# Aligned operands, one table set for Ln and Exp, and a different seam between stages

**Profiler page.** The page is one execution under the profiler, slowest core; times in us unless marked ns, Lnnn a source line. Parts: engine busy times, 40 slices in busy tenths (PEclk is TensorE's granted clock), DMA queues, the critical chain, the costliest instruction groups (busy, mean ns, idle before and its releaser), DMA issues. The chain is left out here.

```text
span 2716.4 us, 43937 instructions
## 1 busy us (share of the span) xinstructions
PE 2533.1 (93%) x18596; PEld 1990.4 (73%) x18620; DVE 1560.7 (57%) x2233; ACT 975.8 (36%) x1454; POOL 319.5 (12%) x254
## 2 busy tenths in 40 slices
PE   6999999989999999999879897899989998999898
PEld 4888766668887666788658785688878766788786
DVE  5375378743653787555546566754455696654422
ACT  5223225542222245543544233433322423433321
POOL 1000030110000301200532220200003101100011
PEclk9999999999999999999889998999999998999999
DMA  4332223223332231222100003323334212223231
GB/s 148 94 93 93 95 94 136 70 90 95 98 94 95 94 136 65 80 100 85 64 6 4 3 4 125 116 94 98 117 142 179 65 54 70 86 93 97 93 110 49
DMA packets 56998, 239.45 MB, mean 88 GB/s; under 512 B 6560, under 2 KB 7328, under 8 KB 48224
## 3 DMA queue, kind: packets, MB, share of 16 engines
q1 hardware_dynamic: 56800, 236.61, 25.1%
HBM read 232.39 MB, written 4.19 MB: 87 GB/s over the span
## 5 line engine op out<-in xcount | busy, mean ns | idle before, releaser
L467 PE MATMUL banks<-h,head 128*128 128x512 f32 x1776 | 416.1, 390 | 0.0
L467 PEld LDWEIGHTS banks<-h,head 128*128 128x128 f32 x1776 | 332.9, 188 | 69.7
L467 PE MATMUL banks<-h,pin_pair 128*128 128x512 f32 x1488 | 354.3, 396 | 0.0
L467 PEld LDWEIGHTS banks<-h,pin_pair 128*128 128x128 f32 x1488 | 278.0, 188 | 66.8
L467 PE MATMUL banks<-h,ff_pair 128*128 128x512 f32 x1296 | 306.8, 395 | 0.0
L467 PEld LDWEIGHTS banks<-h,ff_pair 128*128 128x128 f32 x1296 | 243.4, 188 | 58.7
L3077 DVE TENSOR_TENSOR ff<-ff_c,ff 128x512 fp32r<-128x512 f32 x44 | 30.5, 692 | 212.9 <-ACT ff L3065 211.5
L454 DVE TENSOR_TENSOR head<-first,head 128x1024 fp32r<-128x1024 f32 x74 | 90.5, 1222 | 104.9 <-ACT head L447 104.9
L467 PE MATMUL banks<-h,pab_pair 128*128 128x512 f32 x504 | 116.2, 389 | 0.0
L447 ACT ACTIVATE head<-first 128x1024 fp32r<-128x1024 f32 x74 | 78.1, 1055 | 92.5 <-PE banks L467 92.5
L467 PEld LDWEIGHTS banks<-h,pab_pair 128*128 128x128 f32 x504 | 94.5, 188 | 19.6
(11 more groups left out here) (582 smaller groups left out, 4916.1 us busy)
## 6 DMA issues: line engine op xcount, KB each, us to landing
first<-in_w_in SPq DMA_DIRECT2D x64, 512.0 KB, 3.5
first<-in_ffn_up SPq DMA_DIRECT2D x56, 512.0 KB, 3.7
dn_raw<-in_ffn_down SPq DMA_DIRECT2D x16, 1408.0 KB, 6.7
dil_ring<-in_ada_w SPq DMA_DIRECT2D x20, 1024.0 KB, 7.0
pin_raw<-in_w_in SPq DMA_DIRECT2D x32, 512.0 KB, 3.5
ff_raw<-in_ffn_up SPq DMA_DIRECT2D x28, 512.0 KB, 3.6
mla_ada_ring<-in_ada_w SPq DMA_DIRECT2D x12, 1024.0 KB, 9.7
first<-in_ab_in SPq DMA_DIRECT2D x22, 512.0 KB, 3.5
```

Of the source, the lines that this page charges most:

```text
L467: mm = nc.tensor.matmul(bank, w(a, k), x(b, k), start=k == 0 and i == 0, stop=k == kt - 1 and i == 2)
```

**Starting point.**

| what | value |
|---|---|
| time, median of 3 | 2718.95 us (2718.83 to 2721.77) |
| profiled execution | 2718.22 us, span 2716.4 us |
| PE busy | 2533.1 us, 93% of the span, 18596 instructions |
| DVE, ACT, POOL busy | 1560.7, 975.8, 319.5 us |
| mean granted TensorE clock | 0.97 of full speed |
| PE waits at L411 and L415 in the norm seams | 13.7 us in all |
| table loads of ACT at L131 (before the Exp of the root) | 8, 10.3 us together, 1283 ns each |
| table loads of ACT at L223, L1748, L2914 and L2918 | 7, 3, 1 and 1, 1283 ns each |
| POOL, folds of the squares into acc at L201 | 1.3 to 6.6 us each |

**Computes.**

```python
def rms_norm(x, g):
    xf = x.astype(jnp.float32)
    y = xf * lax.rsqrt(jnp.mean(xf * xf, axis=-1, keepdims=True) + EPS)
    return (y * g.astype(jnp.float32)).astype(x.dtype)
...
def first_block(x, norm_g, w_in, q_norm_g, kv_norm_g, w_uq, w_ukv, w_out, final_g):
...
    for layer in range(DEPTH):
        h = rms_norm(x, norm_g[layer])
        p = h @ w_in[layer]
        c_q, c_kv, k_r, gate_a, dil_qkv, gate_b = jnp.split(p, split_points, axis=-1)
        a = mla_attention(c_q, c_kv, k_r, q_norm_g[layer], kv_norm_g[layer],
                          w_uq[layer], w_ukv[layer], cos_m, sin_m) * jax.nn.silu(gate_a)
        b = dilated_attention(dil_qkv, cos_d, sin_d) * jax.nn.silu(gate_b)
        x = x + jnp.concatenate([a, b], axis=-1) @ w_out[layer]
    return rms_norm(x, final_g)
...
def _conv_ffn(h, w_up, conv_w, conv_b, w_down):
    u, v = jnp.split(h @ w_up, 2, axis=-1)
    u = _dwconv(u, conv_w, conv_b)
    return (jax.nn.silu(u) * v) @ w_down
...
def second_block(...):
...
    for l in range(DEPTH):
        j = l // 2
        shift, scale, gate = _adaln(c, ada_w[l, 0], ada_b[l, 0])
        h = _rmsnorm(x, norm_g[l, 0]) * (1.0 + scale) + shift
        if l % 2 == 0:
            p = h @ ab_w_in[j]
...
            mix = jnp.concatenate([y_a, y_b], axis=-1) @ ab_w_out[j]
        else:
            p = h @ cd_w_in[j]
            y_c = _fourier_mix(p[..., :C_WIDTH])
            y_d = _conformer_conv(p[..., C_WIDTH:], dconv_w[j], dconv_b[j],
                                  dconv_ln_g[j], dconv_ln_b[j])
            mix = jnp.concatenate([y_c, y_d], axis=-1) @ cd_w_out[j]
        x = x + gate * mix
        shift, scale, gate = _adaln(c, ada_w[l, 1], ada_b[l, 1])
        h = _rmsnorm(x, norm_g[l, 1]) * (1.0 + scale) + shift
        x = x + gate * _conv_ffn(h, ffn_w_up[l], ffn_conv_w[l], ffn_conv_b[l], ffn_w_down[l])
    return _rmsnorm(x, final_g)
```

**Modification.** It has five parts. Tensors that are operands of products start at multiples of 256 bytes (before, the shared stock started at a multiple of 32). ScalarE loads the table set that holds both Ln and Exp ahead of the norms, in the recurrent stages too. The norm's sum is started after one slice of products and ended after two, instead of after three. The shares of the shift are formed by GpSimd at the end of the output stage before, in a buffer of their own, and the load of the next stage's first tiles is issued earlier. At the seam of up and down projection the first down tile is rounded in the up stage, and the last hidden tile is gated, rounded and split behind the barrier; only the last slice of the first products waits for it. The same alignment is given to the buffers pin_pair, ff_pair, cd_pair, mla_ukv and the pair of pab, and all output projections that are followed by a norm are handed their shift.

```diff
+LINE = 256
...
+LN_EXP = "natural_log_exp_and_others"
...
-    def sum(self, pe, bank, chain=0, n=0):
-        self.nc.tensor.matmul(self.m.ps[:, bank], self.m.ones[:], self.m.acc[:, chain], start=True, stop=False)
+    def gathered(self, pe, bank, chain=0):
+        self.nc.tensor.matmul(self.m.ps[:, bank], self.m.ones[:], self.m.acc[:, chain], start=True, stop=False,
+                              skip_group_check=True)
+    def whole(self, pe, bank, chain=0, n=0):
         pe.wait_ge(self.squared, n + 1)
-        self.nc.tensor.matmul(self.m.ps[:, bank], self.m.ones[:], self.sq[:, chain], start=False, stop=True)\
+        self.nc.tensor.matmul(self.m.ps[:, bank], self.m.ones[:], self.sq[:, chain], start=False, stop=True,
+                              skip_group_check=True)\
             .then_inc(self.summed, 1)
...
+    def shares(self, pool, shift, place):
+        nc, m = self.nc, self.m
+        shift = shift.rearrange("p (k o) -> p k o", o=1).to_broadcast([P, KD, P])
+        nc.gpsimd.tensor_tensor(place, m.first[:, 0], shift, ALU.mult).then_inc(self.shared, 1)
+        for n, half in enumerate((4, 2, 1)):
+            pool.wait_ge(self.shared, n + 1)
+            to = place[:, 0:half] if half > 1 else m.share[:].rearrange("p (k w) -> p k w", k=1)
+            nc.gpsimd.tensor_tensor(to, place[:, 0:half], place[:, half:2 * half], ALU.add).then_inc(self.shared, 1)
     def table(self, act):
-        self.nc.scalar.activation(self.junk[:], self.m.eps[:], ACT.Ln).then_inc(self.tabled, 1)
+        self.nc.scalar.preload_act_table_set(LN_EXP)
...
-    def shares(self, pool):
-        if self.shift is None:
-            return
-        nc, m = self.nc, self.m
-        pool.wait_ge(self.summed, 2 if self.pair else 1)
-        share = m.acc[:].rearrange("p a b -> p (a b)").rearrange("p (k w) -> p k w", k=KD)
-        shift = self.shift.rearrange("p (k o) -> p k o", o=1).to_broadcast([P, KD, P])
-        nc.gpsimd.tensor_tensor(share, m.first[:, 0], shift, ALU.mult).then_inc(self.multiplied, 1)
-        for n, half in enumerate((4, 2, 1)):
-            pool.wait_ge(self.multiplied, n + 1)
-            nc.gpsimd.tensor_tensor(share[:, 0:half], share[:, 0:half], share[:, half:2 * half], ALU.add)\
-                .then_inc(self.multiplied, 1)
...
-            if k == 3:
-                if self.pair:
-                    self.sum(pe, 6, 1, 0)
-                    self.sum(pe, 7, 0, 1)
-                else:
-                    self.sum(pe, 7)
+            if k == 1:
+                self.gathered(pe, 6 if self.pair else 7, 1 if self.pair else 0)
+            if k == 2:
+                self.whole(pe, 6 if self.pair else 7, 1 if self.pair else 0, 0)
+            if k == 4 and self.pair:
+                self.gathered(pe, 7, 0)
+                self.whole(pe, 7, 0, 1)
...
-                pe.wait_ge(self.multiplied, 4)
-                nc.tensor.matmul(m.ps[:, 5, 0:1], m.acc[:, 0, 0:P], m.ones[:, 0:1], start=True, stop=True,
+                nc.tensor.matmul(m.ps[:, 5, 0:1], m.share[:], m.ones[:, 0:1], start=True, stop=True,
                                  skip_group_check=True).then_inc(self.shifted, 1)
...
-def products_by_half(nc, pe, bank, w, x, kt, t, rounded, split, high, low):
-    pe.wait_ge(rounded, t + 1)
+def products_by_half(nc, pe, bank, w, x, kt, t, rounded, split, high, low, since=0, ready=0):
+    if t >= ready:
+        pe.wait_ge(rounded, t + 1 - ready)
     for k in range(kt):
-        if high is not None:
-            pe.wait_ge(high, k + 1)
+        if high is not None and k >= since:
+            pe.wait_ge(high, k - since + 1)
         nc.tensor.matmul(bank, w(0, k), x(0, k), start=k == 0, stop=False)
     for k in range(kt):
-        if low is not None:
-            pe.wait_ge(low, k + 1)
+        if low is not None and k >= since:
+            pe.wait_ge(low, k - since + 1)
         nc.tensor.matmul(bank, w(0, k), x(1, k), start=False, stop=False)
...
-            pair = two_halves(c.enter_context(nc.sbuf_tensor(f"{name}_pair", [P, 2, 2, kt, P], F32R)))
+            raw = c.enter_context(nc.sbuf_tensor(f"{name}_raw", [P, 3, kt, P], F32))
+            ring = Ring([m.first[:, 0]] + [raw[:, i] for i in range(3)], sem, 1)
+            pair = two_halves(c.enter_context(nc.sbuf_tensor(f"{name}_pair", [P, 2, 2, kt, P], F32R, align_bytes=LINE)))
         else:
-            half = [m.shared(f"{name}_half{n}", n * kt * P, [P, kt, P], F32R) for n in range(3)]
-            own = c.enter_context(nc.sbuf_tensor(f"{name}_pair", [P, kt, P], F32R))
-            pair = [(half[0], half[1]), (own[:], half[2])]
-        parts = c.enter_context(nc.sbuf_tensor(f"{name}_parts", [P, 2, kt, T], F32R)) if whole else src
+            ring = Ring([down.raw, m.shared(f"{name}_raw", 0, [P, kt, P])], sem, 1, 0, 1)
+            low0, low1 = (m.shared(f"{name}_low{n}", (1 + n) * kt * P, [P, kt, P], F32R) for n in range(2))
+            high1 = c.enter_context(nc.sbuf_tensor(f"{name}_pair", [P, kt, P], F32R, align_bytes=LINE))
+            pair = [(down.high, low0), (high1[:], low1)]
+        parts = c.enter_context(nc.sbuf_tensor(f"{name}_parts", [P, 2, kt, T], F32R, align_bytes=LINE)) if whole else src
...
+            place = ada.ring[:, 0, 0:KD // 2].rearrange("p k (b w) -> p (k b) w", b=2) if not whole else \
+                c.enter_context(nc.sbuf_tensor(f"{name}_share", [P, KD, P], F32))[:]
...
+                    if whole and follow is not None and t == KD - 2:
                         sp.wait_ge(split, 5)
                         sp.dma_start(m.first[:], follow).then_inc(following, 16)
...
                 ahead.fold(pool)
+                if gain is not None:
+                    pool.wait_ge(following, 16)
+                    if not whole:
+                        pool.wait_ge(finished, 2)
+                    elif two is not None:
+                        pool.wait_ge(finished, two.steps)
+                    ahead.shares(pool, shift, place)
             @block.scalar
             def _(act):
-                for k in range(kt if whole else 1):
-                    if whole:
-                        nc.scalar.activation(parts[:, 0, k], src[:, k], ACT.Copy).then_inc(high, 1)
+                if not whole:
+                    down.last_upper(act, high)
...
-                    if t == KD - 1:
+                    if t == KD:
                         ahead.table(act)
-                    if t == KD and gain is not None:
-                        act.wait_ge(following, 16)
-                        ahead.head_upper(act)
+                        if gain is not None:
+                            act.wait_ge(following, 16)
+                            ahead.head_upper(act)
...
+                if not whole:
+                    down.last_join(dve)
+                    lower(nc, dve, ring, pair, rounded, split, 0)
+                    down.last_lower(dve, high, low)
...
+                    if gain is not None and t == KD:
+                        ahead.head_lower(dve)
...
-        m.stock_at = -(-nc.sbuf_base // 32) * 32
-        stock = sb("stock", [P, STOCK])
+        m.stock_at = -(-nc.sbuf_base // LINE) * LINE
+        c.enter_context(nc.sbuf_tensor("stock", [P, STOCK], F32, align_bytes=LINE))
...
                 nc.scalar.activation(rr[:, 12], rr[:, 12], ACT.Tanh).then_inc(tanhed, 1)
+                nc.scalar.preload_act_table_set(LN_EXP)
...
+class Down:
+    def __init__(self, nc, m, c, l, ff):
+        self.nc, self.m, self.ff = nc, m, ff
+        self.raw = c.enter_context(nc.sbuf_tensor(f"dn_raw{l}", [P, FF_TILES, P], F32))[:]
+        self.high = c.enter_context(nc.sbuf_tensor(f"dn_high{l}", [P, FF_TILES, P], F32R, align_bytes=LINE))[:]
+        self.last = m.acc[:, 1]
+    def open(self, sem):
+        self.joined = sem("joined")
+    def last_join(self, dve):
+        bank = self.m.ps[:, (2 * FF_TILES - 1) % 8]
+        self.nc.vector.tensor_tensor(self.last, self.last, bank, ALU.mult).then_inc(self.joined, 1)
+    def last_upper(self, act, high):
+        act.wait_ge(self.joined, 1)
+        self.nc.scalar.activation(self.ff[:, 0, FF_TILES - 1], self.last, ACT.Copy).then_inc(high, 1)
+    def last_lower(self, dve, high, low):
+        dve.wait_ge(high, 1)
+        self.nc.vector.tensor_tensor(self.ff[:, 1, FF_TILES - 1], self.last,
+                                     self.ff[:, 0, FF_TILES - 1].bitcast(F32), ALU.subtract).then_inc(low, 1)
...
-        ff = c.enter_context(nc.sbuf_tensor(f"ff{l}", [P, 2, FF_TILES, T], F32R))
-        down = c.enter_context(nc.sbuf_tensor(f"dn_raw{l}", [P, 2, FF_TILES, P], F32))
+        ff = c.enter_context(nc.sbuf_tensor(f"ff{l}", [P, 2, FF_TILES, T], F32R, align_bytes=LINE))
+        down = Down(nc, m, c, l, ff)
...
+                def value(j):
+                    return down.last if j == FF_TILES - 1 else cv[:, j % 2]
...
-                        act.wait_ge(joined, FF_TILES)
```

(61 more changed lines are left out.)

45 lines of the change are left out of this document (25 added, 20 removed).

**Effect.** The edit saved 1.8% of the run time.

The kernel takes 2670.39 us (median of 4, 2667.97 to 2674.16) against 2719.97 us for the kernel before on the same chip: a ratio of 0.9818, with a 95% interval of 0.9801 to 0.9835. The profiled spans are 2716.4 and 2670.4 us, 46.0 us apart.

The account below looks back on a forecast made before the run. TensorE, busy for 93% of the span, was taken to bound the kernel. The terms -22 (pace), -11 (down seam), -8 (norms), -4 (table loads) and +16 (GpSimd's tail) gave -29 us: 2690 us, range 2664 to 2712.

Parts of the forecast that it names:

- placement: Input, up and some down projections: aligned buffers bring 3500 products to the fast pace, 6.4 ns each, 22 us, or nothing.
- the gap of the down seam: Between up and down projections, twice: TensorE's 6.84 us idle falls to some 2.5, saving 9 us.
- the other table loads: Table loads on the path outside the norm seams: removing them gives 4 us.
- GpSimd's tail: Four short output projections: shares after the last fold make the barrier about 4 us later, costing 16 us.
- the term of the norms: Norm seams: an earlier root shortens the waits behind it, 14 us in all, of which 8 are taken.
- The further 2 us by the clock: Down seam: perhaps 2 us more saved by the clock, beside the 9 us of the gaps.
- The root was to come 2.6 us sooner: Norm seams: no 1.28 us table load between Ln and Exp, and an earlier sum, bring the root some 2.6 us sooner.

Follow-up runs that it names:

- gaps, equal modulo 64: Kernel before with only 32-byte gaps ahead of pin_pair, mla_ukv, ff, ff_pair and the second down weight buffer: 2717.32 us, ratio 0.9954.
- gaps by target: Kernel before with only gaps: pin_pair at remainder 96, ff_pair, ff, mla_ukv and second down buffer at 224 modulo 256: 2705.12 us, ratio 0.9942.

**Why the prediction was right, and where it was too small.**

The time fell from 2719.97 to 2670.39 us, by 49.6 us; forecast were 29, and 2690 us in a range of 2664 to 2712. The direction was right, and placement and the gap of the down seam came out as told. Two terms of the sum, the other table loads and GpSimd's tail, were mis-sized by 6.6 and 8.1 us, and the term of the norms came close for a reason that was in part another.

**The main cause is placement.** The forecast took 22 us from two paces of one product: 396 and 395 ns (mean) with pin_pair and ff_pair as weights, 389 ns with pab_pair. It put the difference at about 6.4 ns; by the busy times it is 6.2 ns for ff_pair and 7.5 for pin_pair. The aligned starts, given alone to the kernel before, took 22.6 us off it (ratio 0.9907, 0.989 to 0.9924), and the products on pin_pair and ff_pair fell to 390 and 389 ns. What the forecast left open is why a buffer is slow. It is the pair of operands: the weights and the moving tensor must start at the same remainder modulo 256 bytes. With only gaps inserted, and h left at remainder 224, pin_pair ran at 390 ns at 224 and at 395 ns at 96, and ff_pair at 395 ns at 32 and 389 ns at 224. Aligning everything to 256 is one way to make all pairs agree.

**The down seam** was forecast at 9 us, with TensorE idle for some 2.5 us instead of 6.84, twice. It went to 2.31 and 2.30, 9.06 us. With the first tile's rounding put back behind the barrier the gap was 4.87 us, so 2.56 us of each 4.53 are the rounding. The further 2 us by the clock are not settled. The two down stages fell from 255.6 to 249.6 us, but with the aligned starts alone, and the gap still at 7.00 us, they fell to 250.1 already. All in all they took 250.1 and 251.0 us in two kernels with the fast pace and the long gap, and 248.2, 248.2 and 249.6 in three with the short gap: 0.5 to 2.9 us between the two groups.

**The norms** were forecast at 8 us and gave 9.3, but not by the step that was told; that the sizes agree is in part luck. The root was to come 2.6 us sooner. Counted from each norm's first product, it came 0.9 us sooner on average: 1.7, 1.7, 0.6, 0.7 and 1.4 us in five seams, and 0.9 later in the sixth. At the seam behind oab, the first output projection of the second block, it came after 7.60 us instead of 8.27: the table load of 1.28 us is gone, yet the sum came later, as TensorE, idle for 6.22 us instead of 2.53, ran more of these products at half clock. With the shares put back in the norm's stage the gap was 2.06 us and the root came after 6.36; over the six seams it was then 1.9 us sooner than in the kernel before. ScalarE's timeline at that root in the changed kernel:

```profile
1726.50 0.69 ACT L135 ACTIVATE ff_root<-banks,eps 128x512 f32<-128x512 f32 x1 [4.09 <-PE banks L128]
1727.22 0.63 ACT L137 ACTIVATE ff_root<-ff_root 128x512 f32<-128x512 f32 x1
```

The granted clock of this norm's first part, by windows of the kernel before and of the changed kernel:

```profile
1739.52:1764.07 24.55, 21.55 (x78) 0.93 0.33 107
```

```profile
1720.25:1743.22 22.97, 22.17 (x79) 0.87 0.33 115
```

(Columns: window, length, TensorE's busy time and count, granted clock, DMA share, GB/s.) The gain is in the waits of TensorE behind the root, for the scaled halves and for the next weight tile's: 13.7 us in all before and 4.9 after. With the shares put back they were 11.2, so most of it came with the move of the shares, for which the forecast had no gain in the norms. Beside GpSimd's shares VectorE took 1.74 us for the subtraction of the next weight tile's low half in the kernel before, and 2.31 with the shares put back; with GpSimd idle, in the changed kernel, it took 1.23.

**Other table loads** were sized at 4 us, and this is the first miss: the recurrent mixers lost 9.5 us and the final norm 1.1. Loading Ln and Exp one by one again, in the changed kernel, made the mixers 7.0 us longer, the six norms 4.6 and the final norm 1.3. The Trainium skill, in ScalarE: Activation LUTs, section "Table sets: the hidden batching unit", says that one set holds both functions and that Ln followed by Exp then needs one load; by that rule the trace agrees, with 31 loads instead of 43. In the last recurrent stage alone two loads of 1.28 us stood in the chain, and the gap behind it went from 10.00 to 7.50 us. In the gated stage, the first of the mixers, a load stood ahead of an Exp for which GpSimd and then TensorE waited: TensorE's wait of 3.03 us fell to 0.18 and the stage from 73.1 to 67.3 us, and with the loads back it took 73.2. The whole of the 9.5 us isn't settled: 2.5 remained with the loads back, and the granted clock over these stages was 0.93 before, 0.95 in the changed kernel and 0.94 with the loads back.

**GpSimd's tail** was set against the change with 16 us, and this is the second miss. The shares of the shift end after the last fold and hold back the barrier in four short output projections: idle time ahead of the norm's first product rose from 4.80, 1.36, 2.53 and 0.94 us to 8.08, 4.60, 6.22 and 3.12, 12.4 us in all. With the shares put back the four stages took 202.0 us instead of 215.1, so the tail costs 13.1. But against the kernel before they grew by 7.9 only. In oab TensorE had waited 3.13 us for a weight tile whose load stood in the queue behind the modulations' loads. The timeline of the DMA issues of the kernel before:

```profile
1684.78 0.44 SPq L245 DMA_DIRECT2D oab_raw<-in_ab_out  x1
1700.42 0.80 SPq L660 DMA_DIRECT2D oab_ada_ring<-in_ada_w  x2
1701.27 0.43 SPq L245 DMA_DIRECT2D first<-in_ab_out  x1
```

That of the changed kernel, where the stage starts 18.1 us earlier:

```profile
1666.18 0.91 SPq L663 DMA_DIRECT2D oab_ada_ring<-in_ada_w  x2
1667.14 0.43 SPq L260 DMA_DIRECT2D first<-in_ab_out  x1
```

The third pair of modulation loads now stands behind this tile's load instead of ahead of it, the load into first is issued 3.3 us after the stage's first product instead of 19.3, and the wait is gone. With the shares put back in the norm's stage, this stage took 52.3 us against 57.6 before and 56.4 in the changed kernel, so the rest of the change is worth 5.3 us there. The kernel with the shares put back had a ratio of 0.978 (0.9762 to 0.9799): this part of the change costs about 10 us, and the other parts hide it.

Summed with the measured terms: -24.4 for the pace (10.0 and 8.9 in the input and up projections, and the 5.5 that the aligned starts alone gave in the down projections), -9.1 for the gaps of the down seam, -0.5 for the rest of the down stages, -9.3 for the norms, -10.6 for the mixers and the final norm and +7.9 for the output stages, together, before rounding, -45.9 of the 46.0 us between the two profiles.

**What to carry to other kernels.**

Where one form of product has two paces in the groups by form, compare the starts of its two operands in SBUF modulo 256 bytes before anything else; it costs a gap of a few bytes. Work that is moved off a stage's head must end before the last engine at the tail of the stage ahead, or the barrier hands its length to TensorE (here 12.4 us of idle time in four seams), and more of the products behind it run at half clock. Where work of GpSimd lies beside a chain of VectorE, look whether VectorE's instructions get longer there: here one took 1.74 to 2.31 us instead of 1.23. Judge the parts of a bundled change one by one: here one part lost 10 us inside a gain of 50.

**What the runs showed of the hardware.**

The pace of a 128x512 fp32r product depends on whether its two operands start alike modulo 256 bytes: 389 to 390 ns where they do, 392 to 396 where they don't. Starts are those of the programs' allocation, means those of groups by form:

| kernel | weights | moving | mean ns |
|---|---|---|---|
| before | pin_pair 192 | h 224 | 396 |
| before | ff_pair 0 | h 224 | 395 |
| before | pab_pair 224 | h 224 | 389 |
| before | cd_pair 224 | h 224 | 389 |
| before | dn_half 224 | ff 0 | 395 |
| before | dn_pair 0 | ff 0 | 389 |
| gaps, equal modulo 64 | pin_pair 224 | h 224 | 390 |
| gaps, equal modulo 64 | ff_pair 32 | h 224 | 395 |
| gaps, equal modulo 64 | dn_half 224 | ff 32 | 392 |
| gaps by target | pin_pair 96 | h 224 | 395 |
| gaps by target | ff_pair 224 | h 224 | 389 |
| all aligned | pin_pair 0 | h 0 | 390 |

What in the chip makes it so, and why 224 against 32 cost half as much in the down stage as in the up stage, no run shows.

A switch of tables cost ScalarE 1.30 us: in the kernel with two table sets a load starts at 1666.06 us, lasts 1.28 and is followed by the first ACTIVATE at 1667.36. The Trainium skill, in ScalarE: Activation LUTs, section "What ACT_TABLE_LOAD costs", gives 1283 ns for the load, which agrees, and some 1380 ns of drain beside it, which these rows do not show; the measurement decides.

VectorE is slower beside GpSimd. While GpSimd multiplied and added the shares, VectorE's 128x1024 subtraction took 1.74 to 2.30 us in the kernel before and 2.28 to 2.32 with the shares put back; without GpSimd's work beside it, in the changed kernel, it took 1.22 to 1.23.

A longer gap costs twice. The norms' first products on head, 144 of them, had a mean of 455 ns and 43.3 us of busy time in the kernel before, and 496 ns and 50.4 us in the changed kernel. With the shares put back, which takes the gaps back and keeps the new order of the sum, it was 463 ns and 46.0 us: 4.4 of the 7.1 us go with the gaps, and the rest does not. The groups of the kernel before, of the kernel with the shares put back and of the changed kernel:

```profile
L402 PE MATMUL banks<-h,head 128*128 128x512 f32 x144 | 43.3, 455 | 32.3 <-PEq L68 27.5 <-issue 4.8
```

```profile
L419 PE MATMUL banks<-h,head 128*128 128x512 f32 x144 | 46.0, 463 | 31.9 <-PEq L70 27.0 <-issue 4.9
```

```profile
L404 PE MATMUL banks<-h,head 128*128 128x512 f32 x144 | 50.4, 496 | 44.6 <-PEq L70 36.5 <-issue 8.1
```
